# Cross attention of a decoder layer: queries in two token halves, and another order of work inside a tile

**Profile.** How to read it: one execution, slowest core, us unless ns; L and a number is a source line. 1 busy time by engine, 2 the same in 40 slices (tenths; PEclk the granted TensorE clock), 3 DMA queues, 4 the chain that set the end, 5 groups by cost and what they waited for, 6 DMA issues and landing times.

```text
span 2214.7 us, 32379 instructions
## 1 busy us (share of the span) xinstructions
PE 2082.8 (94%) x13864; PEld 1775.3 (80%) x13864; DVE 913.8 (41%) x1148; ACT 597.8 (27%) x952; POOL 101.7 (5%) x180
## 2 busy tenths in 40 slices
PE   7999999999987679999999997799999999999998
PEld 6999999999964466666667764598899988889996
DVE  6112011111113838777654225534434344443436
ACT  5311111111142136666411224421111121111113
POOL 3120011001020000000010000000000000000000
PEclk9999999999999889999999999999999999999999
DMA  6877774212186347777634120011111111111102
GB/s 210 264 251 240 258 244 155 60 48 58 44 289 249 138 139 224 256 258 241 223 130 158 57 96 20 10 39 57 39 57 38 39 38 39 57 39 58 38 20 81
DMA packets 146129, 274.59 MB, mean 124 GB/s; under 512 B 10922, under 2 KB 83395, under 8 KB 145219
## 3 DMA queue, kind: packets, MB, share of 16 engines
q1 hardware_dynamic: 129874, 181.50, 25.1%
q10 hardware_dynamic: 2656, 46.80, 6.3%
q0 software_dynamic: 13456, 44.23, 5.9%
HBM read 244.72 MB, written 73.77 MB: 144 GB/s over the span
## 4 chain that ended last, share of the span: by engine, by line
PE 88%; DVE 5%; ACT 3%; DMA 2%; issue 2%; SPq 0%; ACTq 0%; DVEq 0%
PE psum L1723 18%; PE psum L1026 13%; PE psum L1030 13%; PE psum L1028 13%; PE psum L1007 5%; PE psum L1567 3%; PE psum L1519 2%; PE psum L1551 1%; PE psum L1379 1%; PE psum L1381 1%; PE psum L1380 1%; PE psum L1623 1%; PE psum L1595 1%; PE psum L1470 1%; PE psum L1537 1%
## 5 line engine op out<-in xcount | busy, mean ns | idle before, releaser
L1026 PE MATMUL psum<-h0H,w0H 128*128 128x368 f32 (+1 forms) x1080 | 239.0, 330 | 1.8 <-DVE w0L L2338 1.8
L1030 PE MATMUL psum<-h0H,w0L 128*128 128x368 f32 (+1 forms) x1080 | 237.2, 328 | 0.0
L1028 PE MATMUL psum<-h0L,w0H 128*128 128x368 f32 (+1 forms) x1080 | 237.0, 328 | 0.0
L2659 DVE TENSOR_TENSOR xt<-psum,xt 128x1024 f32<-128x1024 f32 x144 | 176.1, 1223 | 138.8 <-PE psum L1723 138.8
L1026 PEld LDWEIGHTS psum<-h0H,w0H 128*128 128x128 f32 x1080 | 184.5, 188 | 2.1 <-DVE w0L L2338 2.1
L1030 PEld LDWEIGHTS psum<-h0H,w0L 128*128 128x128 f32 x1080 | 185.6, 188 | 0.0
L1028 PEld LDWEIGHTS psum<-h0L,w0H 128*128 128x128 f32 x1080 | 185.6, 188 | 0.0
L1723 PE MATMUL psum<-wH,hidH 128*128 128x512 f32 (+1 forms) x576 | 177.8, 390 | 0.0
L1723 PE MATMUL psum<-wH,hidL 128*128 128x512 f32 (+1 forms) x576 | 177.7, 390 | 0.0
L1723 PE MATMUL psum<-wL,hidH 128*128 128x512 f32 (+1 forms) x576 | 177.3, 389 | 0.0
L2338 DVE TENSOR_TENSOR w0L<-RA,w0H 128x1024 fp32r<-128x1024 f32 x46 | 56.3, 1225 | 279.0 <-ACT w0H L1774 278.9
(11 more groups left out here) (311 smaller groups left out, 2857.1 us busy)
## 6 DMA issues: line engine op xcount, KB each, us to landing
RA<-in_cache_sb_k SPq DMA_DIRECT2D x128, 256.0 KB, 3.7
RA<-in_cache_sb_v SPq DMA_DIRECT2D x128, 256.0 KB, 4.1
RA<-in_w_in SPq DMA_DIRECT2D x46, 512.0 KB, 6.4
PA<-in_w_up SPq DMA_DIRECT2D x16, 1024.0 KB, 5.4
PA<-in_w_down SPq DMA_DIRECT2D x16, 1024.0 KB, 5.0
out<-in_cache_win_k ACTq DMA_DIRECT2D x8, 2040.0 KB, 9.4
out<-in_cache_win_v ACTq DMA_DIRECT2D x8, 2040.0 KB, 15.2
RA<-in_cache_win_k SPq DMA_DIRECT2D x26, 512.0 KB, 6.5
```

Of the source, the lines that this page charges most:

```text
L1026: pe.matmul(out, wh, rhs_high[:, k, a:b], start=(k == 0), stop=False)
L1028: pe.matmul(out, wh, rhs_low[:, k, a:b], start=False, stop=False)
L1030: last = pe.matmul(out, wl, rhs_high[:, k, a:b], start=False, stop=(k == len(high) - 1))
L2659: nc.vector.tensor_tensor(xt[0:n, t, :], psum[0:n, at:at + 1024], xt[0:n, t, :], ALU.add).then_inc(s_ev, 1)
```

**Starting point.**

| | us |
|---|---|
| median of 3 runs (lowest, highest) | 2218.17 (2216.57, 2220.74) |
| profiled execution: own time, span | 2216.6, 2214.7 |
| busy in the span: TensorE, VectorE, ScalarE | 2082.8 (94%), 913.8 (41%), 597.8 (27%) |
| mean granted clock of TensorE, as a share of full speed | 0.984 |
| ScalarE, each: square of a tile (L1747), turned tile to SBUF (L1754), probabilities of a tile to SBUF (L2057) | 1.06, 1.01, 0.57 |
| VectorE, each: maximum (L2603), scaling (L2612), normed tile (L2136), low half (L2142), residual add (L2626) | 1.22, 1.23, 1.28, 1.23, 1.22 |
| VectorE busy from 1390 to 1400 us | 7.78 |
| granted clock from 1340 to 1350 us, and from 1390 to 1400 us | 0.53, 1.00 |

**Reference program.**

```python
def cross_attend(h, mem_k, mem_v, w_cq, w_co):
    b, t, _ = h.shape
    q = (h @ w_cq).reshape(b, t, MEM_HEADS, HEAD_DIM)          # 4 heads of 64
    s = jnp.einsum('bthd,bmhd->bhtm', q, mem_k).astype(jnp.float32) * HEAD_DIM ** -0.5
    p = jax.nn.softmax(s, axis=-1).astype(mem_v.dtype)
    o = jnp.einsum('bhtm,bmhd->bthd', p, mem_v)
    return o.reshape(b, t, MEM_WIDTH) @ w_co

# in layer_tail
x = x + merged @ w_out
x = x + cross_attend(rms_norm(x, norm_cross), mem_k, mem_v, w_cq, w_co)
hid = jax.nn.relu(rms_norm(x, norm_mlp) @ w_up)
return x + (hid * hid) @ w_down
```

**Modification.** The queries are made for tokens 0 to 511, all 256 channels, and then for tokens 512 to 1023; the turn of the last normed tile and the scores of tile 0 stand between the halves. In the loop, TensorE turns the probabilities, makes the next scores, turns the normed tile of step t-2 (before: t-1), makes the output product and then the values (before: values, normed tile, output product). ScalarE evicts the turned probabilities ahead of the norm (before: behind it). VectorE adds the residual at the end of a step (before: at the start of the next), and the low half goes a step later. The split of the MLP's first weights into halves moves from ahead of the loop into its last step. The probabilities `pX` get another place in SBUF.

```diff
# TensorE
+            def cross_queries(half):
+                pe.wait_ge(s_he, row_at[("cross", 4 * half + 3)] + 1)
+                for c in range(2):
+                    out = bank(4 + 2 * half + c)
+                    for k, w in enumerate(column_tile(wcq, KT, SLOTW, c)):
+                        last = pe.matmul(out, w, hT[:, k, 512 * half:512 * half + 512], start=(k == 0), stop=(k == KT - 1))
+                last.then_inc(s_lin, 1)
...
-                if t >= 2:
-                    pe.wait_ge(s_hl2, t - 1)
+                if t >= 3:
+                    pe.wait_ge(s_hl2, t - 2)
...
                 for t in range(TT - 1):
                     cross_turn(t)
                     if t + 1 < TT - 1:
                         cross_scores(t + 1)
+                    if t >= 2:
+                        pe.wait_ge(s_cev, t + 1)
+                        pe.wait_ge(s_cea, t + 1)
+                        cross_normed(t - 2)
+                    cross_project(t)
                     cross_values(t)
-                    if t:
-                        cross_normed(t - 1)
-                    cross_project(t)
+                cross_normed(TT - 3)
+                cross_project(TT - 1)
                 free_set(unit_no[("up", 0, 0)])
                 first_up_slice(0)
                 cross_normed(TT - 2)
-                cross_project(TT - 1)
                 first_up_slice(1)
                 cross_normed(TT - 1)
...
-            unit_by_chunk(("cq", 0), column_tile(wcq, KT, SLOTW, 0), hT, residual_tokens, SEQ)
-            unit(("cq", 1), column_tile(wcq, KT, SLOTW, 1), hT, SEQ)
+            cross_queries(0)
+            turn_residual(TT - 1)
+            pe.wait_ge(s_kml, 32)
             unit_emptied(pe, ("cq", 0))
+            cross_scores(0)
...
+            cross_queries(1)
             unit_emptied(pe, ("cq", 1))
             cross_attention()
# ScalarE
+            cross_queries(0)
+            turned_out(("cross", order_mlp[TT - 1]), hT, 1024)
...
-            split_weights(("up", 0))
...
             cross_exponential(0)
+            cross_queries(1)
             for t in range(TT - 1):
+                cross_turned(t)
                 if t:
                     cross_norm(t - 1)
-                cross_turned(t)
+                if t >= 2:
+                    turned_out(("mlp", order_mlp[t - 2]), hTH, 1024)
                 if t + 1 < TT - 1:
                     cross_exponential(t + 1)
+                else:
+                    split_weights(("up", 0))
                 cross_out(t)
-                if t:
-                    turned_out(("mlp", order_mlp[t - 1]), hTH, 1024)
             cross_norm(TT - 2)
+            turned_out(("mlp", order_mlp[TT - 3]), hTH, 1024)
+            cross_norm(TT - 1)
             turned_out(("mlp", order_mlp[TT - 2]), hTH, 1024)
-            cross_norm(TT - 1)
             turned_out(("mlp", order_mlp[TT - 1]), hTH, 1024)
# VectorE
-            split_weights(("up", 0))
...
             for t in range(TT - 1):
-                if t:
-                    cross_add(t - 1)
                 cross_turned(t)
                 if t + 1 < TT - 1:
                     cross_maximum(t + 1)
+                else:
+                    split_weights(("up", 0))
                 if t:
                     cross_normed(t - 1)
+                if t >= 2:
+                    cross_low(t - 2)
                 if t + 1 < TT - 1:
                     cross_scale(t + 1)
-                if t:
-                    cross_low(t - 1)
-            for j in range(TT - 2, TT):
-                cross_add(j)
-                cross_normed(j)
-                cross_low(j)
+                cross_add(t)
+            cross_normed(TT - 2)
+            cross_low(TT - 3)
+            cross_add(TT - 1)
+            cross_normed(TT - 1)
+            cross_low(TT - 2)
+            cross_low(TT - 1)
```

More of the change, by code:

```diff
@@ L254, in pieces @@
             at = 1536 * (u % 2)
-            if n <= 512 or n == SEQ:
+            if n <= 512:
                 return [(psum[:, at:at + n], lambda t: t[:, 0:n])]
@@ L430, in hybrid_decoder_kernel @@
         ktx = cut(PA, 4096, 4, 2, GW)
-        pX = cut(PA, 23552, 2, HPG, MEM)
+        pX = cut(PA, 36480, 2, HPG, MEM)
         pTX = cut(PA, 27648, 2, 8, P)
@@ L992, in banks @@
                 at = 1536 * (u % 2)
-                ends = CHUNKS if n == TOK else [(0, 512), (512, SEQ)] if n == SEQ else [(0, n)]
+                ends = CHUNKS if n == TOK else [(0, n)]
                 return [(psum[:, at + 512 * c:at + 512 * c + b - a], a, b) for c, (a, b) in enumerate(ends)]
@@ L1006, in unit @@
                     for out, a, b in banks(u, n):
[L1007 to L1016, removed]
                         last = pe.matmul(out, w, rhs[:, k, a:b], start=(k == 0), stop=(k == len(lhs) - 1))
@@ L1492, in cross_attention @@
             def cross_attention():
[L1493 to L1497, removed]
                 for t in range(TT - 1):
@@ L1697, in _ @@
             pe.wait_ge(s_xa, 2 * TT)
-            unit_by_chunk(("cq", 0), column_tile(wcq, KT, SLOTW, 0), hT, residual_tokens, SEQ)
-            unit(("cq", 1), column_tile(wcq, KT, SLOTW, 1), hT, SEQ)
+            cross_queries(0)
+            turn_residual(TT - 1)
+            pe.wait_ge(s_kml, 32)
             unit_emptied(pe, ("cq", 0))
+            cross_scores(0)
+            for u, k in enumerate(sm):
+                if k[0] == "sx":
+                    pe.wait_ge(s_oe, u + 1)
+            cross_queries(1)
             unit_emptied(pe, ("cq", 1))
@@ L2013, in _ @@
                 output_high(q)
[L2014 to L2019, removed]
+            for p in range(TT):
+                act.wait_ge(s_xa, TT + p + 1)
+                if p >= 2:
+                    act.wait_ge(s_ht, row_at[("cross", order_mlp[p - 2])] + 1)
+                row_norm(("cross", order_mlp[p]), xt[:, order_mlp[p], :], hn[:, p % 2, :])
                 if p >= 1:
@@ L2035, in _, with cross_queries @@
                     quad_evacuate(act, nc.scalar.copy, 3, 0)
[L2036 to L2039, removed]
+            def cross_queries(half):
+                act.wait_ge(s_lin, unit_no[("cq", half)] + 1)
+                nc.scalar.mul(qcT[:, :, 512 * half:512 * half + 512],
+                              bank(4 + 2 * half, 2).rearrange("p (c n) -> p c n", c=2), HD ** -0.5).then_inc(s_ea, 1)
+            cross_queries(0)
+            turned_out(("cross", order_mlp[TT - 1]), hT, 1024)
             def split_weights(key):
```

**Estimate beforehand.** Two waits of TensorE, not its work, were taken to bound the kernel where the change acts: at the start and in each tile. Gains 10 + 9 - 1 = 18 gave 2200, between 2195 and 2208; faster 0.94.

**After the run.** The kernel now needs 0.9% less time.

The kernel after takes 2197.89 us, median of 4 runs (2194.95 to 2199.00), against 2217.37 for the kernel before: a ratio of 0.991, 95% interval 0.9897 to 0.9922, so 19.5 us less. The forecast was 2200, from 2195 to 2208. The profiled execution's span is 2196.9, with a mean granted clock of 0.986.

What follows compares the result with a forecast made beforehand.

Steps and rivals of the forecast that it cites:

- 10 for the start: Start of the stage: tile 0's softmax hides under the second query half's 13.75, so turn(0) ends near 1339.4 instead of 1349.67.
- 9 for the loop: Each tile's 1.64 wait before the values goes; about 11 gained in all, 9 less semaphore steps.
- a loss of 1: From turn(7) to the third up slice: 27 to 28 instead of 26.6, as the first weight split stalls VectorE.
- evicting first: Loop: ScalarE evicts its half of the turned probabilities before the norm; TensorE would then need 7.6 a tile instead of 9.25.
- ScalarE's and VectorE's round: Loop: turn, eviction 0.57, norm 1.7, turned-out copy 1.0, exponential 1.94, scaling 1.45 give about 7.8; VectorE about 7.3 busy.
- six tiles at 1.45 and two at some 2: Loop: six tiles gain 1.45 each, the first two some 2 each by skipped stages, about 11 in all.
- semaphore steps: Loop: a deduction that takes the gain from about 11 to 9.
- the strongest counter-case: Loop: nearly full VectorE holds each tile at 9.25, clock falls in new gaps; 2218; same 0.03, slower 0.03.
- the strongest case against: Same case: moved split delays the last three tiles, and the start's 10 is eaten; 2218; same 0.03, slower 0.03.

**Why the prediction was right.**

The main cause of the 19.5 us is that TensorE stopped waiting at two places in the cross attention: at its start, and in each step of its loop. From the first query product to the MLP's third up slice the stage shrank from 131.6 to 112.2 us, by 19.4: 8.7 at the start, 12.1 in the loop, and 1.5 lost at the end. The forecast was 2200, and 2197.9 was measured. It summed 10 for the start, 9 for the loop and a loss of 1 to 18; between the points that it took, which are the ends of the first and of the last turn of probabilities, the three came to 9.6, 11.3 and a loss of 1.5. That the stage's 19.4 meets the 19.5 of the medians so closely is in part chance: in the two profiled executions the span shrank by 17.8, as the stage began 3.2 later after the change and another 1.6 were saved behind it. The terms one by one:

**The start.** The prediction said that the softmax of tile 0, which ran with TensorE idle, would hide under the second half of the queries, and that tile 0's probabilities would be through their turn 31.7 us after the first query product; it took 32.2 (1311.03 to 1343.24), and 41.8 before. (The terms that it lists end where that turn begins; the turn itself, 0.9, is in its sum unnamed.) So the size was right. The chain before also held 1.80 on ScalarE and 2.29 on VectorE for the split of the MLP's first weights ahead of tile 0's maximum, and the prediction's list (eviction, scores, maximum, exponential, scaling) left them out. With the new loop, the split moved into it, but the queries as before, the start already went from 39.8 to 37.0; the halves brought it to 31.1. This division holds for that order only. With the halves, tile 0's scaling is over 9.0 us before the second half ends, no transfer runs any more from 1328 on, and the two parts of the split take 1.9 and 2.3: an estimate from these numbers is that the halves alone would have hidden the split too, in its old place, and given the whole gain of the start. That kernel was not run.

The halves also spared TensorE slow matmuls: with the new loop alone it waited 5.0 for the first scaling, the granted clock of the 7 us from there was 0.56 (1.00 in the kernel after, from 1342 to 1349), and turn(0) to turn(7) took 54.2 instead of 51.9. By the medians the new loop, with the queries as before, gained 11 us (2218.3 to 2207.1) and the halves 9 more (2207.1 to 2197.9). Of these 9, 5.9 lie at the start and 2.3 in the loop; 1.3 more lie at the end, in matmuls behind a wait that both kernels have and that ran slower in the one without the halves.

**The step of the loop.** A step took 9.25 us before, of which TensorE waited 1.64 ahead of the values. The prediction read this wait, which the chain calls issue, as ScalarE's: it normed a tile before it evicted the turned probabilities. The timeline confirms it: that eviction ends at 1396.70 and the values start at 1396.79. But the prediction went on as if evicting first were enough, and this step was incomplete. With nothing but that swap the kernel before took 2218.4 against 2218.3: the wait moved behind the values, to the turn of the normed tile, 1.74 long, and a step stayed at 9.25. With the normed tile turned a step later, but the eviction behind the norm as before, a step took 8.87 and the kernel 2204.3. Two waits lay side by side in each step, and only with both gone does it fall to 7.59. The step came out near the forecast because the change had the later turn in it as well, which the prediction did not name as needed; to that extent it was lucky. The third part, the output product ahead of the values, is worth nothing that these runs can tell: undone, 2196.4.

**What bounds the step now.** The forecast had 7.8, from ScalarE's and VectorE's round. Measured are 7.59, TensorE's own work, without a gap in the chain. The term for the loop was mis-sized on its way: six tiles at 1.45 and two at some 2 are 12.7, not the 11 that it wrote, and between the first and the last turn lie seven steps, not eight. Nor does any run show the 2 us that it took off for semaphore steps: the seven steps gained 1.44, 2.08, 1.95 and four times about 1.66, 12.1 in all from start to start. VectorE, busy 8.9 to 9.3 us of each 10 from 1360 to 1390, did not hold the step; the strongest counter-case, a step kept at 9.25 by it, did not come.

**The end.** The prediction named the moved split as a stall there and gave it 1 us of loss; 1.5 was lost (27.7 to 29.2). The loss against what was possible is larger. VectorE stands 4.24 us before the split's second part, waiting for ScalarE, with the next normed tile and a low half behind it in its program; so this part of the strongest case against, that the split delays the last tiles, did come. TensorE waits 3.30 for that low half, and the matmuls behind the wait ran slowly (an output product 4.65 instead of 3.44 us, granted clock 0.73 from 1404.7 to 1410.9). With the split in the first step instead, the end took 24.1 and the kernel 2191.7. The Trainium skill's page "PSUM — Partial Sum Buffer", section "Engine vs sequencer instructions", says that the queues of ScalarE and VectorE are strict first-in, first-out; this trace agrees: the normed tile's scale was ready at 1397.3 and the tile was made only from 1402.3 on, behind the split.

Not tried: the kernel after with the normed tile turned in its old step and nothing else changed. That the later turn is needed is shown by the swap in the kernel before, where TensorE waits for just that tile. Not tried alone either: the residual add at the end of the step, the low half a step later, and the halves with the split in its old place.

**What to carry to other kernels.**

A wait in the chain names what ended last, not all that is late: before moving one operation, look at when the next thing that the engine needs is ready, since the wait may only move there, as it did here with no gain. Work taken out of one engine's program has to be put where that engine is idle and its input is there: the same split of weights cost 2.8 us ahead of the first tile (with the queries in one piece) and 5 us in the last step, and in the first step's idle time next to nothing. Producing the input in two halves lets the first dependent chain run under the second half, and here it saved the slow matmuls after the gap as well.

**What the runs showed of the hardware.**

The granted clock after a wait of TensorE was not the same after equal waits. Busy time, granted clock and DMA share of the 4 us from the start of the third up slice, which follows a wait of 2.5 in either kernel (columns: stretch, length, busy us of PE, PEld, DVE, ACT and POOL, each with its instructions, clock, DMA share, GB/s); the kernel before:

```profile
1439.40:1443.40 4.00, 3.98 (x15) 4.00 (x16) 2.29 (x1) 0.42 (x1) 0.00 (x0) 0.57 0.05 13
```

and the kernel after:

```profile
1423.20:1427.20 4.00, 4.00 (x25) 4.00 (x26) 2.29 (x1) 0.40 (x1) 0.00 (x0) 1.00 0.05 10
```

Before, the clock was for most of the stretch at its lower level (1.2 of 2.4 GHz; 0.57 of full speed on average) and 15 matmuls went through; after, it stayed at the upper one and 25 did, which is worth about 1.6 us by an estimate (10 matmuls at 0.16 each). The kernel with the split in the first step was at the lower level there too (0.57, 15 matmuls), the one with the values first was not (1.00, 25). In these two TensorE had been busy without a gap for the 10 us up to the wait, so how busy it had been does not tell them apart. What decides it was not found, and by the same estimate 1 to 2 us of a difference between such kernels can come from it.
